# Attention outputs in one 316-column matmul per key tile, the two column sets added by VectorE

## The chip, the cores and the metric

The kernel runs on the eight NeuronCores of one Trainium2 chip. The cores do not talk to each other: each computes 128 of the 1024 token rows, and all run the same program. Each core has TensorE (PE, matrix products; results go to PSUM banks), VectorE (DVE), ScalarE (ACT), GpSimd (POOL) and SyncE (SP, which only issues DMAs here). The metric is the device time of the slowest core in microseconds (us). The kernel before takes 821.69 us (median of three runs, 820.65 to 822.65).

## The reference

One attention layer and one Conformer convolution layer, each followed by a SwiGLU feed-forward network (FFN), with LayerNorms between. The part that the change touches:

```python
def attend(blk):
    s = (einsum('bqhd,bkhd->bhqk', qn, k_nope) + einsum('bqhd,bkd->bhqk', qr, k_rope)) * scale
    p = softmax(s, axis=-1)
    return einsum('bhqk,bkhd->bqhd', p, v)        # 16 heads, v has 64 columns a head
o = ...; h = o @ w_o                              # then LayerNorm(alpha * x + h), FFN, ...
```

All is float32. SEQ is 1024, D_MODEL 1024, D_FF 2816.

## The kernel before

Every float32 product is made of products of two parts: a value rounded to the matmul's type (`_hi`) and the rest (`_lo`), so one logical product is three matmuls, hi x hi, hi x lo and lo x hi. ACT makes the high parts (a cast), DVE or POOL the low parts (a subtraction).

A core needs its 128 rows and 15 on either side for the convolution, so its query window has WIN = 158 columns. Keys and values are computed for all 1024 tokens. Attention goes by pairs of heads, i = 0 to 7, heads 2i and 2i+1. PE's order in one pair (after the setup) is: `keys(i+1)` (12 matmuls of 512 columns); `scores(2i)` (8 key tiles x 3 matmuls of 158 columns into three banks, `st_ps`); `outputs(2i-1)`; `scores(2i+1)`, with a `guard_scores` matmul of 512 columns after every second key tile; `values` (24 matmuls of 256 columns), with four more guard scores; `outputs(2i)`, in whose middle `turn_max` transposes the row maxima. The order is written out by hand; each engine has its own instruction stream, and they meet at semaphores.

`guard_scores` gives rough scores, from which DVE takes the row maxima (`maxima`, L1218), since the exponent needs a maximum before the exact scores exist. The guards alternate between two banks, so the third guard of a pair waits until DVE has read the first, and so on. The maxima then go through PE (`turn_max`, L543) and ACT into two extra rows of q (L892), for which `scores(2i+2)` waits.

`outputs(n, t)` (L579 to L581) adds, for key tile t of head n, three matmuls of 158 columns into bank 4: v_hi x p_hi, v_lo x p_hi and v_hi x p_lo. The stationary operand is v (128 key rows x 128 columns: 64 columns of v and 64 of ones, whose result is the softmax's denominator; v_lo has its 64 columns only), the moving operand is p. `divide(n)` on DVE then takes the reciprocal of rows 64 to 127 of the bank (L1233, o_rec) and multiplies rows 0 to 63 by it (L1234, o_f, semaphore o_done). PE may start the outputs of the next head when o_done says so. ACT splits p into p_hi (L908), POOL makes p_lo (L1478), then ACT and POOL split o_f (`split_outputs`).

After the last head PE waits for o_done of all 16 heads and goes on with the product by w_o (`rows_product`, L620 to L625: five matmuls of 512 columns per half chunk). Its weights arrive as chunks 0 to 7 (512 KB each) through a ring of six raw buffers: SP loads, ACT casts w_hi (L804), DVE (L1088) or POOL (L1435) subtracts w_lo, and a raw buffer is loaded again when its w_lo is made. DVE does w_lo of chunks 0, 1 and 3 between `divide(14)` and `divide(15)`; ACT casts chunks 4 to 7 after its part of the last `split_outputs`. Chunk 8 and later ones go into weight slots which the w_o product frees one by one. POOL asks for the LayerNorm rows `gb` (L1504) only after its part of chunks up to 11. `norm(0)` needs the w_o product and gb; the FFN follows.

Of the kernel before, what the change touches and what calls it, by code (L numbers as in the profile page):

```python
# [19 lines left out]
F32 = mybir.dt.float32  # L20
F32R = mybir.dt.float32r
I32 = mybir.dt.int32
ALU = mybir.AluOpType
# [3 lines left out]
P = 128  # L27
# [4 lines left out]
HEADS, NOPE, ROPE, VDIM = 16, 64, 32, 64  # L32
# [12 lines left out]
WIN = OWN + 2 * PAD  # L45
# [12 lines left out]
NT = SEQ // P  # L58
# [71 lines left out]
def trunk(nc, xT, x_tok, positions, mask, cols_in, rows_in, b_in, b_out, wd, uq, ukv, chunks, out):  # L130
    ctx = ExitStack()
    with ctx:
# [3 lines left out]
        def sem(name):  # L136
            return ctx.enter_context(nc.semaphore(name))
# [18 lines left out]
        def region(start_kb, *specs):  # L156

            got = []
            with ExitStack() as r:
                gaps[0] += 1  # L160
                if start_kb:
                    r.enter_context(nc.sbuf_tensor(f"gap{gaps[0]}", [P, start_kb * 256], F32))
                for name, shape, dt in specs:
                    got.append(r.enter_context(nc.sbuf_tensor(name, shape, dt)))
            return got
# [8 lines left out]

        V_BLOCKS, V_STEPS = 2 * NT * 4, 2 * QUADS
        [v_lo] = region(187, ("v_lo", [P, V_BLOCKS, VDIM], F32R))
        (k_hi, k_lo, v_hi, p_f, p_hi, p_lo, ukv_hi, ukv_lo, ckv_hi, ckv_lo, q_hi, q_lo) = region(
            24, ("k_hi", [P, 2, 2, SEQ], F32R), ("k_lo", [P, 2, 2, SEQ], F32R),
            ("v_hi", [P, V_BLOCKS, P], F32R),
            ("p_f", [P, 2, NT, WIN], F32), ("p_hi", [P, 2, NT, WIN], F32R), ("p_lo", [P, 2, NT, WIN], F32R),  # L180
            ("ukv_hi", [P, 2, NKV, 4 * P], F32R), ("ukv_lo", [P, 2, NKV, 4 * P], F32R),
            ("ckv_hi", [P, NKV, SEQ], F32R), ("ckv_lo", [P, NKV, SEQ], F32R),
            ("q_hi", [P, HEADS, WIN], F32R), ("q_lo", [P, HEADS, WIN], F32R))
# [8 lines left out]
                   for n in ("pos_i", "ang", "turns", "cosv", "sinv", "absr")])  # L192
        cq_f, cq_hi, cq_lo = region(194, ("cq_f", [P, NQ, WIN], F32), ("cq_hi", [P, NQ, WIN], F32R),
                                    ("cq_lo", [P, NQ, WIN], F32R))
        act_hi, act_lo, act_h, o_f, o_rec = region(
            174, ("act_hi", [P, NK, P], F32R), ("act_lo", [P, NK, P], F32R), ("act_h", [P, NK, HSET], F32R),
            ("o_f", [P, 2, WIN], F32), ("o_rec", [P, 2, WIN], F32))

        slots_hi, slots_lo = [], []
        for s in range(SLOTS):  # L200
# [16 lines left out]
        bank = [ctx.enter_context(nc.psum_tensor(f"bank{i}", [P, HALF], F32)) for i in range(5)]  # L217
# [24 lines left out]
            "max_ps", "max_read", "max_done", "maxT_ps", "max_row"))  # L242
        s_ps, p_done, p_hi_done, p_lo_done = sem("s_ps"), sem("p_done"), sem("p_hi_done"), sem("p_lo_done")
        o_ps, o_done, oT_hi_done, oT_lo_done = sem("o_ps"), sem("o_done"), sem("oT_hi_done"), sem("oT_lo_done")
        used = sem("used")
        y_done, sum_ps, centred, sq_done, var_ps, var_done, rstd_done, diag_done, rstd_ps, scaled = (sem(n) for n in (
            "y_done", "sum_ps", "centred", "sq_done", "var_ps", "var_done", "rstd_done", "diag_done", "rstd_ps", "scaled"))
        act_hi_done, act_lo_done, act_zeros = sem("act_hi_done"), sem("act_lo_done"), sem("act_zeros")
# [10 lines left out]
        block = ctx.enter_context(nc.Block())  # L259
        halves = [slice(0, HALF), slice(HALF, SEQ)]  # L260
        tok = [slice(t * P, (t + 1) * P) for t in range(NT)]
        wide, own_cols = slice(0, WIN), slice(PAD, PAD + OWN)
# [133 lines left out]
        def _(pe):  # L396
            mm = nc.tensor.matmul
# [172 lines left out]
            def outputs(n, t):  # L570

                if t == 0:
                    pe.wait_ge(p_lo_done, n + 1)
                    pe.wait_ge(v_lo_done, 2 * (n // 4) + 2)
                    pe.wait_ge(zeros_done, 1)
                    if n:
                        pe.wait_ge(o_done, n)
                b, block = n % 2, 4 * (NT * (n // 4 % 2) + t) + n % 4
                mm(bank[4][:, wide], v_hi[:, block, :], p_hi[:, b, t, :], start=t == 0, stop=False)  # L579
                mm(bank[4][0:VDIM, wide], v_lo[:, block, :], p_hi[:, b, t, :], start=False, stop=False)  # L580
                ins = mm(bank[4][:, wide], v_hi[:, block, :], p_lo[:, b, t, :], start=False, stop=t == NT - 1)  # L581
                if t == NT - 1:
                    ins.then_inc(o_ps, 1)

# [133 lines left out]
                    pe.wait_ge(hid_lo_done, hid_before(g0) + f // 2 + 1)  # L718
                return ready

            pe.wait_ge(o_done, HEADS)
            rows_product(WO_CHUNK, NK, act_hi, act_lo, act_h, lambda k: pe.wait_ge(oT_lo_done, k + 1))
            turn_norm(0)
            groups(0, GROUPS, act_ready(0))
# [47 lines left out]
        def _(act):  # L772
# [131 lines left out]
            def split_probs(n):  # L904
                act.wait_ge(p_done, n + 1)
                if n >= 2:
                    act.wait_ge(o_ps, n - 1)
                copy(p_hi[:, n % 2], p_f[:, n % 2]).then_inc(p_hi_done, 1)  # L908

            def split_outputs(i):  # L910
                act.wait_ge(o_done, 2 * i + 2)
# [156 lines left out]
        def _(v):  # L1068
            V = nc.vector
# [3 lines left out]
            def link(ins):  # L1073

                own_steps[0] += 1
                ins.then_inc(dve_steps, 1)
                v.wait_ge(dve_steps, own_steps[0])
# [149 lines left out]
            def divide(n):  # L1227

                i, j = divmod(n, 2)
                v.wait_ge(o_ps, n + 1)  # L1230
                if n >= 4 and j == 0:
                    v.wait_ge(oT_lo_done, i - 1)
                link(V.reciprocal(o_rec[0:VDIM, j, :], bank[4][VDIM:P, wide]))  # L1233
                tt(o_f[VDIM * j:VDIM * (j + 1), i % 2, :], bank[4][0:VDIM, wide], o_rec[0:VDIM, j, :], ALU.mult  # L1234
                   ).then_inc(o_done, 1)

            split_keys(0)
# [185 lines left out]
        def _(pool):  # L1423
# [50 lines left out]
            def split_probs(n):  # L1474
                pool.wait_ge(p_hi_done, n + 1)
                if n >= 2:
                    pool.wait_ge(o_ps, n - 1)
                G.tensor_tensor(p_lo[:, n % 2], p_f[:, n % 2], p_hi[:, n % 2], sub).then_inc(p_lo_done, 1)  # L1478

            def split_outputs(i):  # L1480
                pool.wait_ge(oT_hi_done, i + 1)
# [178 lines left out]
```

## Time and profile before

The profiled execution has a span of 823.9 us on its slowest core (core 7), from the first instruction to the last; the page shows no time around it, and the median of the timed runs is 821.7, 2.2 us lower.

| | |
|---|---|
| time, median of three runs | 821.69 us |
| profiled span, all cores | 809.3 to 823.9 us |
| PE busy | 654.2 us (79%), 3292 matmuls |
| DVE, ACT, POOL busy | 518.1 (63%), 374.5 (45%), 320.9 us (39%) |
| chain that ended last | PE 39%, DVE 29%, DMA 14%, issue 7%, ACT 6%, POOL 4% |
| HBM read | 104.99 MB, 128 GB/s over the span |
| attention | about 142 to 326 us |

Busy time is the union of the instructions' durations. A matmul's duration contains its way through the array, which overlaps with the next one's, so what a matmul costs in a dense stretch is the distance between two starts, not its duration. The granted clock is given as a share of 2.4 GHz: 1.00 is 2.4 GHz and 0.50 is 1.2 GHz.

### The profile page before, as it was taken

What the parts mean: (1) busy time and instruction counts of PE and PEld (TensorE: products, weight loads), DVE (VectorE), ACT (ScalarE), POOL (GpSimd) and SP (SyncE); (2) the same over time, 40 slices, a digit from 0 to 9 for tenths busy, and PEclk for the clock granted to TensorE, in tenths of its full rate; (3) what the DMA queues carried; (4) which work ended last, traced back from release to release, by engine and by line L of the source; (5) the groups of instructions that cost most, each with busy time, mean ns of one, the idle gap of its engine ahead of it and who ended that gap; (6) DMA issues with size and microseconds to landing.
All of it is one profiled execution on the core that took longest, in us unless ns stands there. A gap on an engine that the chain in (4) does not pass through costs nothing.

```text
span 823.9 us, 8850 instructions; the slowest of 8 cores (809.3 to 823.9 us)
## 1 busy us (share of the span) xinstructions
PE 654.2 (79%) x3292; PEld 536.3 (65%) x3292; DVE 518.1 (63%) x665; ACT 374.5 (45%) x598; POOL 320.9 (39%) x234
## 2 busy tenths in 40 slices
PE   2798673799999998959988949968855866977595
PEld 2688572688999987647766637746645855755484
DVE  5505687446667745467676656444599976776674
ACT  4722135154545424427544455433356244656551
POOL 4322535133433333325332444304789323344351
PEclk9795555779999955869999968888978877899788
DMA  6531130000000002916655549805441015888880
GB/s 185 182 105 40 51 103 25 12 15 27 26 1 2 1 1 100 286 55 208 200 190 199 196 145 300 297 1 182 136 167 52 1 29 211 274 294 265 280 271 36
DMA packets 29844, 106.09 MB, mean 129 GB/s; under 512 B 3404, under 2 KB 3660, under 8 KB 29674
## 3 DMA queue, kind: packets, MB, share of 16 engines
q1 hardware_dynamic: 28362, 99.76, 36.8%
q0 software_dynamic: 1440, 5.77, 2.0%
q8 instruction: 26, 0.43, 0.2%
q14 instruction: 16, 0.13, 0.0%
HBM read 104.99 MB, written 0.52 MB: 128 GB/s over the span
## 4 chain that ended last, share of the span: by engine, by line
PE 39%; DVE 29%; DMA 14%; issue 7%; ACT 6%; POOL 4%; SPq 0%; POOLq 0%; ACTq 0%; DVEq 0%
DMA raw<-chunks 12%; DVE w_lo L1088 8%; DVE conv L1364 4%; PE bank L620 3%; PE bank L401 3%; PE bank L621 3%; PE bank L402 3%; PE bank L403 3%; PE bank L622 3%; PE st_ps L403 3%; PE st_ps L402 2%; PE st_ps L401 2%; POOL w_lo L1435 2%; PE bank L538 2%; DVE diags L1375 2%
## 5 line engine op out<-in xcount | busy, mean ns | idle before, releaser
L804 ACT CAST w_hi<-raw 128x1024 fp32r<-128x1024 f32 x164 | 169.2, 1051 | 147.0 <-DMA raw<-chunks 124.8
L1088 DVE TENSOR_TENSOR w_lo<-raw,w_hi 128x1024 fp32r<-128x1024 f32 x110 | 203.3, 1892 | 25.4 <-ACT w_hi L804 25.2
L1435 POOL TENSOR_TENSOR w_lo<-raw,w_hi 128x1024 fp32r<-128x1024 f32 x54 | 135.6, 2514 | 101.7 <-ACT w_hi L804 98.9
L620 PE MATMUL bank<-w_hi,act_hi 128*128 128x512 f32 x240 | 102.5, 427 | 26.2 <-DVE w_lo L1088 12.7
L621 PE MATMUL bank<-w_lo,act_hi 128*128 128x512 f32 x240 | 99.2, 413 | 0.0
L622 PE MATMUL bank<-w_hi,act_lo 128*128 128x512 f32 x240 | 97.8, 407 | 0.0
L620 PEld LDWEIGHTS bank<-w_hi,act_hi 128*128 128x128 f32 x240 | 48.2, 201 | 47.2 <-issue 22.8
L1478 POOL TENSOR_TENSOR p_lo<-p_f,p_hi 128x1264 fp32r<-128x1264 f32 x16 | 46.2, 2887 | 81.4 <-ACT p_hi L908 81.4
L622 PEld LDWEIGHTS bank<-w_hi,act_lo 128*128 128x128 f32 x240 | 48.2, 201 | 11.0
L621 PEld LDWEIGHTS bank<-w_lo,act_hi 128*128 128x128 f32 x240 | 48.5, 202 | 9.0
L1218 DVE TENSOR_REDUCE tile_max<-bank 128x1 f32<-128x512 f32 (+1 forms) x64 | 42.1, 683 | 15.7 <-PE bank L538 15.4
L625 PE MATMUL bank<-w_lo,act_h 128*64 128x512 f32 x120 | 47.7, 397 | 0.0
L624 PE MATMUL bank<-w_hi,act_h 128*64 128x512 f32 x120 | 47.6, 397 | 0.0
L739 PE MATMUL bank<-glu,diags 128*128 128x128 f32 x248 | 31.8, 295 | 18.8 <-DVE diags L1375 18.8
L739 PEld LDWEIGHTS bank<-glu,diags 128*128 128x128 f32 x248 | 31.2, 210 | 19.1 <-issue 18.8
L1335 DVE TENSOR_TENSOR gate<-bank,gate 128x256 f32<-128x256 f32 x22 | 9.3, 424 | 52.6 <-ACT gate L992 52.5
L579 PE MATMUL bank<-p_hi,v_hi 128*128 128x158 f32 x128 | 39.9, 312 | 1.7 <-DVE o_f L1234 1.7
L581 PE MATMUL bank<-p_lo,v_hi 128*128 128x158 f32 x128 | 39.7, 310 | 0.0
L1520 POOL TENSOR_TENSOR gate_h<-gate_h,up_h 30x256 f32<-30x256 f32 x11 | 9.6, 874 | 76.2 <-ACT gate_h L996 76.2
L401 PE MATMUL st_ps<-q_hi,k_hi 98*128 98x158 f32 x128 | 37.8, 295 | 1.8 <-ACT p_f L902 1.8
L538 PE MATMUL bank<-k_hi,q_hi 96*128 96x512 f32 (+1 forms) x64 | 28.3, 453 | 13.5 <-ACT k_hi L878 12.6
L402 PE MATMUL st_ps<-q_lo,k_hi 98*128 98x158 f32 x128 | 38.8, 303 | 0.0
(254 smaller groups left out, 1608.9 us busy)
## 6 DMA issues: line engine op xcount, KB each, us to landing
raw<-chunks SPq DMA_DIRECT2D x164, 512.0 KB, 5.6
raw<-xT SPq DMA_DIRECT2D x8, 512.0 KB, 5.5
gb<-rows_in POOLq DMA_DIRECT2D x8, 512.0 KB, 6.3
raw<-uq SPq DMA_DIRECT2D x8, 384.0 KB, 4.6
raw<-wd SPq DMA_DIRECT2D x8, 352.0 KB, 6.7
raw<-ukv SPq DMA_DIRECT2D x4, 512.0 KB, 3.3
bin_b<-b_in POOLq DMA_DIRECT2D x1, 1024.0 KB, 6.4
res<-x_tok SPq DMA_DIRECT2D x1, 512.0 KB, 3.5
```

Of the source, the lines that this page charges most:

```text
L401: mm(dst, a_hi, b_hi, start=start, stop=False)
L402: mm(dst, a_hi, b_lo, start=False, stop=False)
L403: return mm(dst, a_lo, b_hi, start=False, stop=stop)
L620: mm(main, a_hi, w_hi, start=start, stop=False)
L621: mm(main, a_hi, w_lo, start=False, stop=False)
L622: ins = mm(main, a_lo, w_hi, start=False, stop=stop)
L624: mm(halo, a_h, w_hi, start=start, stop=False)
L625: ins = mm(halo, a_h, w_lo, start=False, stop=stop)
L739: ins = mm(block_bank[c][:, 0:OWN], diags[:, c % 2, j, :], glu[:, b, j:j + OWN], start=j == 0, stop=j == TAPS - 1)
L804: ins = copy(h, r)
L1088: ins = tt(l, r, h, sub)
L1435: ins = G.tensor_tensor(l, r, h, sub)
```

## The change

For each key tile the p_hi and p_lo columns now lie side by side in one tile, `p_split[:, b, t, 0 or 1, :]`. One matmul of 316 columns multiplies v_hi by both; the second matmul adds v_lo x p_hi into the first 158 columns. Bank 4 then holds two column sets, and a new DVE instruction adds them into SBUF (L1235 of the changed kernel, o_sum, semaphore o_folded). The reciprocal and the multiplication read o_sum. PE waits for o_folded of the head before instead of o_done. The wait for o_done of all heads ahead of the w_o product is gone; the product still waits chunk by chunk for oT_lo_done.

```diff
-                        pe.wait_ge(o_done, n)
+                        pe.wait_ge(o_folded, n)
                 b, block = n % 2, 4 * (NT * (n // 4 % 2) + t) + n % 4
-                mm(bank[4][:, wide], v_hi[:, block, :], p_hi[:, b, t, :], start=t == 0, stop=False)
-                mm(bank[4][0:VDIM, wide], v_lo[:, block, :], p_hi[:, b, t, :], start=False, stop=False)
-                ins = mm(bank[4][:, wide], v_hi[:, block, :], p_lo[:, b, t, :], start=False, stop=t == NT - 1)
+                mm(bank[4][:, 0:2 * WIN], v_hi[:, block, :], p_split[:, b, t].rearrange("p s n -> p (s n)"),
+                   start=t == 0, stop=False, skip_group_check=True)
+                ins = mm(bank[4][0:VDIM, wide], v_lo[:, block, :], p_split[:, b, t, 0, :], start=False,
+                         stop=t == NT - 1, skip_group_check=True)
...
-            pe.wait_ge(o_done, HEADS)
             rows_product(WO_CHUNK, NK, act_hi, act_lo, act_h, lambda k: pe.wait_ge(oT_lo_done, k + 1))
...
-                copy(p_hi[:, n % 2], p_f[:, n % 2]).then_inc(p_hi_done, 1)
+                copy(p_split[:, n % 2, :, 0, :], p_f[:, n % 2]).then_inc(p_hi_done, 1)
...
-                link(V.reciprocal(o_rec[0:VDIM, j, :], bank[4][VDIM:P, wide]))
-                tt(o_f[VDIM * j:VDIM * (j + 1), i % 2, :], bank[4][0:VDIM, wide], o_rec[0:VDIM, j, :], ALU.mult
+                if n:
+                    v.wait_ge(o_done, n)
+                V.tensor_reduce(o_sum[:], bank[4][:, 0:2 * WIN].rearrange("p (s n) -> p n s", s=2),
+                                axis=mybir.AxisListType.X, op=ALU.add).then_inc(o_folded, 1)
+                v.wait_ge(o_folded, n + 1)
+                link(V.reciprocal(o_rec[0:VDIM, :], o_sum[VDIM:P, :]))
+                tt(o_f[VDIM * j:VDIM * (j + 1), i % 2, :], o_sum[0:VDIM, :], o_rec[0:VDIM, :], ALU.mult
                    ).then_inc(o_done, 1)
...
-                G.tensor_tensor(p_lo[:, n % 2], p_f[:, n % 2], p_hi[:, n % 2], sub).then_inc(p_lo_done, 1)
+                G.tensor_tensor(p_split[:, n % 2, :, 1, :], p_f[:, n % 2], p_split[:, n % 2, :, 0, :], sub).then_inc(p_lo_done, 1)
```

TensorE from the last outputs into the w_o product, with the semaphores that an instruction waits for, before:

```order
L579 MATMUL bank<-p_hi,v_hi 128x158
L580 MATMUL bank<-p_hi,v_lo 64x158
L581 MATMUL bank<-p_lo,v_hi 128x158
L620 MATMUL bank<-w_hi,act_hi 128x512 [waits oT_lo_done,lo_dve,o_done]
L621 MATMUL bank<-w_lo,act_hi 128x512
```

and now:

```order
L579 MATMUL bank<-p_split,v_hi 128x316
L581 MATMUL bank<-p_split,v_lo 64x158
L621 MATMUL bank<-w_hi,act_hi 128x512 [waits oT_lo_done,lo_dve]
L622 MATMUL bank<-w_lo,act_hi 128x512
```

Two matmuls stand where three stood, and the first one of the w_o product no longer names o_done. (The changed file's line numbers are one or more higher from there on.)

VectorE in the middle of a pair of heads, between the low part of the keys and the first maxima (bank is bank 4 for o_sum and o_rec, the guards' banks for tile_max), before:

```order
L1202 TENSOR_TENSOR k_lo<-bank,k_hi 64x512 x3
L1233 RECIPROCAL o_rec<-bank 64x158 [waits o_ps]
L1234 TENSOR_TENSOR o_f<-bank,o_rec 64x158 [waits dve_steps]
L1218 TENSOR_REDUCE tile_max<-bank 128x1 [waits max_ps] x2
```

and now:

```order
L1202 TENSOR_TENSOR k_lo<-bank,k_hi 64x512 x3
L1235 TENSOR_REDUCE o_sum<-bank 128x158 [waits o_done,o_ps]
L1238 RECIPROCAL o_rec<-o_sum 64x158 [waits o_folded]
L1239 TENSOR_TENSOR o_f<-o_sum,o_rec 64x158 [waits dve_steps]
L1218 TENSOR_REDUCE tile_max<-bank 128x1 [waits max_ps] x2
```

One instruction is added ahead of the reciprocal, and the maxima stand behind it. Nothing else changes its place on any engine.

## Rows read from the trace of the kernel before

**Rows 1.** Windows, core 7: stretch, its length, each engine's busy us (instructions), clock, DMA.

```profile
63.60:128.20 64.60, 48.30 (x208) 44.96 (x208) 47.50 (x82) 17.86 (x29) 27.91 (x15) 0.50 0.22 70
179.60:292.10 112.50, 108.53 (x845) 100.36 (x843) 77.93 (x121) 54.89 (x98) 42.82 (x26) 1.00 0.03 10
288.80:292.20 3.40, 2.76 (x14) 1.51 (x13) 3.22 (x7) 2.16 (x5) 1.53 (x3) 1.00 0.00 0
292.30:326.40 34.10, 29.67 (x147) 28.70 (x147) 14.50 (x15) 9.99 (x15) 11.61 (x7) 0.50 0.09 26
326.40:329.70 3.30, 3.19 (x8) 2.30 (x9) 1.28 (x2) 3.21 (x5) 1.43 (x3) 0.50 1.00 377
329.80:334.80 5.00, 5.00 (x24) 3.54 (x23) 5.00 (x2) 3.16 (x3) 3.99 (x2) 1.00 0.89 293
```

**Rows 2.** Timeline, PE, pair 2: start us, duration, engine, line, stationary shape, columns.

```profile
208.87 0.28 PE L579 MATMUL bank<-p_hi,v_hi 128*128 128x158 f32 x1
208.98 0.24 PE L580 MATMUL bank<-p_hi,v_lo 128*64 128x158 f32 x1
209.05 0.28 PE L581 MATMUL bank<-p_lo,v_hi 128*128 128x158 f32 x1
209.17 0.27 PE L579 MATMUL bank<-p_hi,v_hi 128*128 128x158 f32 x1
211.25 0.28 PE L401 MATMUL st_ps<-q_hi,k_hi 98*128 98x158 f32 x1
```

**Rows 3.** Timeline, PE, the same pair later.

```profile
213.75 0.40 PE L538 MATMUL bank<-k_hi,q_hi 96*30 96x512 f32 x1
...
220.67 0.27 PE L543 MATMUL bank<-ident,row_max 128*2 128x128 f32 x1 [0.68 <-DVE row_max L1224]
...
222.52 0.40 PE L402 MATMUL bank<-ckv_lo,ukv_hi 128*128 128x512 f32 x1
222.75 0.39 PE L403 MATMUL bank<-ckv_hi,ukv_lo 128*128 128x512 f32 x1
```

**Rows 4.** Timeline, DVE, the same pair.

```profile
208.59 2.59 DVE L1202 TENSOR_TENSOR k_lo<-bank,k_hi 64x512 fp32r<-64x512 f32 x4 [3.47 <-ACT k_hi L878]
211.45 1.15 DVE L1233 RECIPROCAL o_rec<-bank 64x158 f32<-64x158 f32 x1 [0.26 <-PE bank L581]
212.63 0.32 DVE L1234 TENSOR_TENSOR o_f<-bank,o_rec 64x158 f32<-64x158 f32 x1
212.98 1.89 DVE L1218 TENSOR_REDUCE tile_max<-bank 128x1 f32<-128x512 f32 x3
```

**Rows 5.** Timeline, ACT, the same pair.

```profile
209.93 0.43 ACT L902 ACTIVATE p_f<-st_ps 128x316 f32<-128x316 f32 x1
```

**Rows 6.** Timeline, PE, last pair of heads and after it.

```profile
303.73 0.42 PE L579 MATMUL bank<-p_hi,v_hi 128*128 128x158 f32 x1
303.94 0.34 PE L580 MATMUL bank<-p_hi,v_lo 128*64 128x158 f32 x1
304.07 0.42 PE L581 MATMUL bank<-p_lo,v_hi 128*128 128x158 f32 x1
304.29 0.42 PE L579 MATMUL bank<-p_hi,v_hi 128*128 128x158 f32 x1
...
319.69 0.47 PE L579 MATMUL bank<-p_hi,v_hi 128*128 128x158 f32 x1 [1.68 <-DVE o_f L1234]
...
326.51 0.79 PE L620 MATMUL bank<-w_hi,act_hi 128*128 128x512 f32 x1 [2.08 <-DVE o_f L1234]
```

**Rows 7.** Timeline, POOL and DVE, the end of attention.

```profile
316.38 2.87 POOL L1478 TENSOR_TENSOR p_lo<-p_f,p_hi 128x1264 fp32r<-128x1264 f32 x1 [0.48 <-ACT p_hi L908]
...
319.47 5.45 DVE L1088 TENSOR_TENSOR w_lo<-raw,w_hi 128x1024 fp32r<-128x1024 f32 x3
324.96 1.15 DVE L1233 RECIPROCAL o_rec<-bank 64x158 f32<-64x158 f32 x1
```

**Rows 8.** Chain of waits that ended last: start us, length, what.

```profile
342.08 9.44 DMA gb<-rows_in
```

More of the change, by code:

```diff
@@ L176, in trunk @@
         [v_lo] = region(187, ("v_lo", [P, V_BLOCKS, VDIM], F32R))
-        (k_hi, k_lo, v_hi, p_f, p_hi, p_lo, ukv_hi, ukv_lo, ckv_hi, ckv_lo, q_hi, q_lo) = region(
+        (k_hi, k_lo, v_hi, p_f, p_split, ukv_hi, ukv_lo, ckv_hi, ckv_lo, q_hi, q_lo) = region(
             24, ("k_hi", [P, 2, 2, SEQ], F32R), ("k_lo", [P, 2, 2, SEQ], F32R),
             ("v_hi", [P, V_BLOCKS, P], F32R),
-            ("p_f", [P, 2, NT, WIN], F32), ("p_hi", [P, 2, NT, WIN], F32R), ("p_lo", [P, 2, NT, WIN], F32R),
+            ("p_f", [P, 2, NT, WIN], F32), ("p_split", [P, 2, NT, 2, WIN], F32R),
             ("ukv_hi", [P, 2, NKV, 4 * P], F32R), ("ukv_lo", [P, 2, NKV, 4 * P], F32R),
@@ L194, in trunk @@
                                     ("cq_lo", [P, NQ, WIN], F32R))
-        act_hi, act_lo, act_h, o_f, o_rec = region(
+        act_hi, act_lo, act_h, o_f, o_sum, o_rec = region(
             174, ("act_hi", [P, NK, P], F32R), ("act_lo", [P, NK, P], F32R), ("act_h", [P, NK, HSET], F32R),
-            ("o_f", [P, 2, WIN], F32), ("o_rec", [P, 2, WIN], F32))
+            ("o_f", [P, 2, WIN], F32), ("o_sum", [P, WIN], F32), ("o_rec", [P, WIN], F32))
         slots_hi, slots_lo = [], []
@@ L244, in trunk @@
         o_ps, o_done, oT_hi_done, oT_lo_done = sem("o_ps"), sem("o_done"), sem("oT_hi_done"), sem("oT_lo_done")
-        used = sem("used")
+        used, o_folded = sem("used"), sem("o_folded")
         y_done, sum_ps, centred, sq_done, var_ps, var_done, rstd_done, diag_done, rstd_ps, scaled = (sem(n) for n in (
```

## The prediction

> **What bounds the kernel now.** I read the page first: PE is busy 79% of the span and holds 39% of the chain that ended last, so time taken off PE counts where nothing else waits. Then the windows over attention [rows 1]: from 179.6 to 292.1 us PE has the full clock and hardly a hole (108.5 busy of 112.5), from 292.3 to 326.4 it has half the clock. So I need the cost of a matmul at both clocks, which the timeline of PE gives, and the instructions that PE meets, from the timelines of the other engines.
>
> At full clock one key tile of outputs takes 0.30 us, from 208.87 to 209.17 [rows 2]: 0.11 to the next start where the next stationary operand has 128 columns and is loaded behind another one of 128, 0.07 around the 64-column v_lo. A matmul of 512 columns takes 0.23 [rows 3], so 158 columns alone would need only about 0.07 (158/512 x 0.23): the 0.11 is the load of 128 stationary columns. At half clock a key tile takes 0.56 (303.73 to 304.29): 0.21, 0.13 and 0.22 [rows 6]. There the 0.13 is 158 columns at 1.2 GHz, and 0.21 again the load.
>
> **The change part by part.**
>
> *The matmuls.* 128 steps (16 heads x 8 tiles) go from three matmuls to two. The 316 columns need 316/512 x 0.23 = 0.14 us at full clock, and the 64-column load is hidden under them; v_lo's 158 columns need 0.07, and the 128-column load behind them starts with them. A step takes 0.21 to 0.22, not 0.30: 0.085 less, 0.68 a head. Bounds: no less than 0.18 (one load of 0.11 and 0.07), no more than 0.30. At half clock 316 columns need 0.26 and v_lo 0.13: 0.395, not 0.56, 1.3 us less a head.
>
> The Trainium skill, "TensorE: Matmul & The Clock Gate", section "Back-to-back issue gap", has a rule that speaks against this gain: a matmul of N columns costs N/2.4 + 2.5 ns warm. By it a step would take 0.205 us before and 0.203 after, since the columns are the same 474. The trace disagrees, with 0.30 [rows 2]; what would follow stands among the rivals.
>
> *The fold.* DVE gets 16 additions of 316 elements into 158, out of PSUM. There is no such row. By DVE's own rows, 158 elements take 0.32 and three maxima over 512 elements 1.89, 0.63 each [rows 4]; 316 lie between, at 0.46 by a straight line. Bounds: 0.32, and 1.15, what the reciprocal takes for 158. I take 0.48, since it stands alone and is an addition like its neighbours. The reciprocal stays at 1.15; the product reads SBUF alone, perhaps 0.05 faster.
>
> *A pair of heads at full clock.* Does PE's gain reach the end of the pair? First half: outputs(2i-1) ends 0.68 earlier. scores(2i+1) follows at 211.25 [rows 2] and needs the exponentials, done at 210.36 [rows 5], so it can start at 210.57. But DVE finishes k_lo only at 211.18 [rows 4]. The division, which began at 211.45, begins at 211.20, and with the fold the division takes 2.0 and not 1.5, so the first maximum starts at about 213.2 instead of 212.98. The third guard score waits for it to end, 0.7 later, and goes at 213.95 instead of 213.75 [rows 3]. The 0.68 is lost and 0.2 more: from here the pair is 0.2 late. Second half: the first four steps of outputs(2i) are 0.34 faster, but turn_max behind them waits for the maxima (0.68 idle, [rows 3]), so this is lost as well. The last four steps keep their 0.34. Sum: -0.14 a pair. Queued behind the waiting guard are the rest of the scores and all of PE; nothing on ACT or POOL is waited for there, as p_hi and p_lo of a head are made half a pair ahead of their use.
>
> Pair 0 has no first half: -0.34. Pairs 1 to 6 give 6 x -0.14 = -0.85, and pair 6 ends at half clock, -0.3 more. scores(14) starts 1.5 earlier.
>
> *The last pair.* It has no guards, so PE keeps what it gains. outputs(13) -1.3. Now the clock. From 292.3 to 326.4 it stays at half through 158-column matmuls whose loads leave gaps between the columns; so it did from 63.6 to 128.2, over 64 us of such matmuls. It rose at 329.7, after 3.2 us of 512-column matmuls back to back [rows 1]. The new outputs(13) is 3.2 us in which the columns follow each other without such gaps. I expect the clock to rise at about its end. Then scores(15), 24 matmuls, goes from 0.213 to 0.111 each: -2.45; outputs(14) from 8 x 0.56 to 8 x 0.215: -2.75. p_lo(15) is late by nothing but scores(15), and ends at 319.25 - 5.2 = 314.0 [rows 7]. outputs(15), which began at 319.69 [rows 6], begins at 314.1; PE has stood idle for 4 us, so at half clock again: 3.2 us, to 317.3. The wait for the fold of head 14 is covered by that for p_lo.
>
> *The w_o product.* It started at 326.51, released by o_f of the last head [rows 6]. That wait is removed. What is late next is w_lo of chunk 0, which DVE has by then: its three w_lo of 5.45 us [rows 7] start after the division of head 14, at about 312. So PE goes on at 317.3, 9.2 us earlier.
>
> *What is given back.* norm(0) needs gb, whose transfer ends the chain at 351.5 [rows 8]. POOL asks for it after chunk 11, whose raw buffer is free after w_lo of chunk 5, and this one stands behind split_outputs(7) and so behind the last division. That division waits on DVE for the three w_lo (324.96, [rows 7]): 312 + 5.45 = 317.5, ends 6.9 earlier than before. So gb comes between 6.9 and 9.2 us earlier, and I take 8.0. The FFN and all behind it start from the same state, 8.0 earlier.
>
> Sum: outputs(15) starts 5.6 earlier (319.69 to 314.1) and is 1.3 shorter, the removed wait gives 2.3 (outputs(15) ended at 319.69 + 4.5 = 324.2, the w_o product began at 326.51): 9.2, of which gb takes back 1.2: 8.0. Profiled execution 823.9 - 8.0 = 815.9; against the median of the runs, which is 2.2 lower, 821.7 - 8.0 = **813.7**.
>
> **The rivals.**
>
> 1. *The clock does not rise inside the last pair.* Then scores(15) and outputs(14) keep half clock. scores(14) -1.5, outputs(13) -1.3, p_lo(15) at 316.45, outputs(15) to 319.7, the w_o product 6.8 earlier; the last division ends 3.4 earlier, gb 3.4 to 6.8: 5.2, so 816.5. For it: the bursts are only 3.2 us long with 5 us of scores between them.
>
> 2. *The fold costs the pairs more.* With 1.15 instead of 0.48 the third guard is 0.67 later in each of six pairs: +4.0, so 817.7. At 0.69 it is +1.2. For it: the two halves are read 158 elements apart. Against: all DVE rows here go by element count.
>
> 3. *Slower: the clock falls in the middle of attention.* It fell at 292.2, after a stretch in which PE waited between guard scores for the maxima (14 matmuls in 3.4 us, where the whole stretch at full clock has 845 in 112.5, 25 in as long) [rows 1]. The change makes PE wait about 0.9 us for the third guard, where it did not wait before, and about 1.0 instead of 0.68 at turn_max. If the clock falls there, values, guards, outputs and keys up to the next rise run at half: 24 x 0.1, 4 x 0.2, 8 x 0.18 and part of 12 x 0.2 for their columns at half the rate, some 5 us a pair. Two pairs cancel the gain; all of pairs 1 to 5 give +25 - 8 = +17: 839. Against: the values and keys that surround the waits are dense, and turn_max's wait of 0.68 never cost the clock in 112 us.
>
> 4. *Columns alone count.* If a step gained nothing (0.30 stays), the pairs would lose 0.2 each, +1.2; outputs(15) would start 0.4 earlier, and the w_o product without its wait 2.3 earlier; with the last division 0.5 later nearly all is given back at gb: 821.5. By the skill's rule above this is what happens; rows 2 and 6 say no.
>
> **How the numbers follow.** Forecast 0.46; rival 1 0.25; rival 2 0.12; rival 3 0.07; rival 4 and other ways in which the gain is given back later 0.10. The forecast's own range is 811.5 to 815.5 (gb 6.9 to 9.2 earlier, and 1 us either way for the pairs). The range of 8 in 10 takes in rivals 1 and 2: 810.5 to 818.5. A measurement of this kernel can tell about 0.2% (1.6 us) from no change. Faster by more: the forecast, rivals 1 and 2 and a part of the rest, 0.87. Within it: 0.05. Slower: rival 3 and a little, 0.08.
>
> **What would show it.** Steps of 0.21 to 0.22 from one L579 to the next in pair 2; L1235 at 0.48; a wait of L538 for tile_max of 0.8 to 0.9 us in each pair; turn_max's wait at 1.0; pairs of 18.65 instead of 18.8 us; the clock at 1.00 for scores(15) (24 starts 0.11 apart); L621 right behind the last L581, with chunk 0 ready; gb landing at about 343.5. I am wrong if a pair takes more than 19.3 us or the clock reads 0.50 between 190 and 285, or if the w_o product starts early but norm(0) does not.

## The result and the profile after: slower by 1.25%

The changed kernel takes **832.45 us** (median of four, 830.31 to 833.71) beside 822.17 for the kernel before in the same comparison (820.65 to 823.34): a ratio of 1.0125 with a 95% interval of 1.0102 to 1.0149. I had forecast 813.7 with a range of 810.5 to 818.5, so both the side and the range were wrong. In some executions of any kernel the cores of one die are granted a lower clock and take some per cent longer; the ratios leave these out, the medians and the ranges in brackets here and below do not.

Four stretches, cut at rows of PE that both kernels have, show where the time went. They are means over the 8 cores of each profiled execution, in us:

| | pairs: 2nd to 8th turn_max | last pair: 8th turn_max to first w_o matmul | w_o product and norm(0): to the first matmul of FFN 0 | the rest: from there to the end |
|---|---|---|---|---|
| before | 112.8 | 30.7 | 34.0 | 459.8 |
| after | 126.7 | 24.5 | 37.3 | 458.0 |
| forecast | 112.0 | 22.3 | 35.2 | 459.8 |

(The forecast's row is its own sum: six pairs of -0.14; the w_o product 9.2 earlier, 0.85 of it from those pairs; 1.2 given back. The table leaves out what lies ahead of the 2nd turn_max: 181.3 us before and 179.1 after in the mean, but from 176.7 to 183.5 on single cores, so I read nothing from it.) The last pair did gain, 6.1 us of the forecast 8.4, and the stretch of the first norm took 3.3 of them back. But six pairs, in which I had expected to gain 0.85, lost 13.9, and that decides.

One ordinary pair of the profile after (core 3, the slowest) shows how. First the timeline of VectorE, with start, duration, engine, line, operation and operands, and the idle time ahead in brackets; it answers to [rows 4]:

```profile
231.91 2.59 DVE L1202 TENSOR_TENSOR k_lo<-bank,k_hi 64x512 fp32r<-64x512 f32 x4 [2.96 <-ACT k_hi L878]
234.53 0.49 DVE L1235 TENSOR_REDUCE o_sum<-bank 128x158 f32<-128x316 f32 x1
235.06 1.14 DVE L1238 RECIPROCAL o_rec<-o_sum 64x158 f32<-64x158 f32 x1
236.23 1.64 DVE L1239 TENSOR_TENSOR o_f<-o_sum,o_rec 64x158 f32<-64x158 f32 x1
237.89 1.88 DVE L1218 TENSOR_REDUCE tile_max<-bank 128x1 f32<-128x512 f32 x3
```

and of GpSimd in the same stretch:

```profile
235.03 2.65 POOL L1483 TENSOR_TENSOR p_split<-p_f,p_split 128x1264 fp32r<-128x1264 f32 x1 [6.43 <-ACT p_split L908]
```

The addition starts right behind k_lo and takes 0.49, as forecast. The reciprocal takes 1.14, as before. The product takes **1.64 us instead of 0.32**. It starts while GpSimd's p_lo runs and ends (237.87) 0.19 after GpSimd does (237.68); so it goes in all six of these pairs, 1.63 to 1.64 each time. The same instruction half a pair earlier, with GpSimd idle beside it, takes what it took before:

```profile
228.63 0.32 DVE L1239 TENSOR_TENSOR o_f<-o_sum,o_rec 64x158 f32<-64x158 f32 x1
```

So the maxima start 3.36 us behind the addition's start, where I had 2.0. The timeline of PE in that pair, which answers to [rows 3], shows what waits for them and what it brings:

```profile
238.64 0.41 PE L538 MATMUL bank<-k_hi,q_hi 96*30 96x512 f32 x1 [1.78 <-DVE tile_max L1218]
...
239.88 0.28 PE L402 MATMUL bank<-ukv_lo,ckv_hi 128*128 128x256 f32 x1
240.00 0.36 PE L403 MATMUL bank<-ukv_hi,ckv_lo 128*128 128x256 f32 x1
240.16 0.42 PE L401 MATMUL bank<-ukv_hi,ckv_hi 128*128 128x256 f32 x1
240.38 0.42 PE L402 MATMUL bank<-ukv_lo,ckv_hi 128*128 128x256 f32 x1
...
246.26 0.27 PE L543 MATMUL bank<-ident,row_max 128*2 128x128 f32 x1
```

The third guard score waits 1.78 us, and 1.4 us after PE resumes, the 256-column matmuls between the guards go from 0.12 apart to 0.22: the clock has fallen. The windows of the same core show the wait and the fall (columns as in [rows 1]):

```profile
225.30:234.50 9.20, 9.16 (x65) 8.39 (x66) 5.72 (x9) 5.52 (x10) 2.39 (x1) 1.00 0.17 59
236.90:238.60 1.70, 0.00 (x0) 0.00 (x0) 1.67 (x3) 0.00 (x0) 0.78 (x1) 1.00 0.00 0
240.00:243.40 3.40, 3.40 (x17) 3.21 (x16) 1.55 (x3) 2.46 (x5) 1.53 (x3) 0.51 0.00 0
243.50:246.30 2.80, 2.77 (x22) 2.39 (x20) 2.04 (x6) 1.07 (x2) 1.70 (x1) 1.00 0.02 6
```

PE has no matmul at all for 1.7 us, then 3.4 us of dense work at half clock (0.51), then full clock again. All ordinary pairs of all cores take 20.9 to 21.0 us against 18.8 before. Every core also has one such pair of 22.3 to 22.5 (core 4 has two), in which the half clock lasts longer (core 3: 216.2 to 222.8), and the last of the six is 20.0 to 20.8.

The outputs' key tile, which answers to [rows 2], takes 0.25 to 0.26 us from one L579 to the next:

```profile
209.93 0.23 PE L581 MATMUL bank<-p_split,v_lo 128*64 128x158 f32 x1
210.00 0.35 PE L579 MATMUL bank<-p_split,v_hi 128*128 128x316 f32 x1
210.18 0.23 PE L581 MATMUL bank<-p_split,v_lo 128*64 128x158 f32 x1
210.25 0.35 PE L579 MATMUL bank<-p_split,v_hi 128*128 128x316 f32 x1
```

That is less than 0.30, but 0.07 + 0.18 and not 0.07 + 0.14. The weight loads of the same stretch (PEld) say why:

```profile
210.18 0.19 PEld L579 LDWEIGHTS bank<-p_split,v_hi 128*128 128x128 f32 x1
210.29 0.14 PEld L581 LDWEIGHTS bank<-p_split,v_lo 128*64 128x64 f32 x1
210.44 0.19 PEld L579 LDWEIGHTS bank<-p_split,v_hi 128*128 128x128 f32 x1
```

v_hi's load starts only when v_lo's matmul does (210.18), v_lo's 0.11 later. So 0.11 of load stands ahead of 0.14 of columns.

Behind attention, the w_o product now starts right behind the last output, without the wait of [rows 6]:

```profile
334.01 0.33 PE L581 MATMUL bank<-p_split,v_lo 128*64 128x158 f32 x1
334.14 0.71 PE L621 MATMUL bank<-w_hi,act_hi 128*128 128x512 f32 x1
```

and the first norm stands still until gb lands, which in [rows 8] ended the chain just as well:

```profile
356.44 0.15 DVE L1287 TENSOR_SCALAR mean_var<-mean_var 128x1 f32<-128x1 f32 x1
360.85 1.42 DVE L1290 SCALAR_TENSOR_TENSOR res<-res,mean_var,gb 128x512 f32<-128x512 f32 x2 [4.26 <-DMA gb<-rows_in]
```

### The profile page after: what moved, and what is told of

It is laid out like the page before. It is cut to its first block, busy times and chain, and to the rows that moved or that the text cites. A ratio compares the mean times of both kernels' runs of the same rounds, so it can differ in the third digit from the quotient of the medians.

```text
span 831.4 us, 8619 instructions; the slowest of 8 cores (819.1 to 831.4 us)
## 1 busy us (share of the span) xinstructions
PE 650.7 (78%) x3164; PEld 529.1 (64%) x3164; DVE 517.8 (62%) x681; ACT 374.7 (45%) x598; POOL 325.0 (39%) x234
## 4 chain that ended last, share of the span: by engine, by line
DVE 31%; PE 31%; DMA 16%; ACT 9%; issue 6%; POOL 5%; SPq 0%; POOLq 0%; ACTq 0%; DVEq 0%
DMA raw<-chunks 14%; DVE w_lo L1088 7%; DVE conv L1369 4%; POOL w_lo L1440 3%; PE bank L401 3%; PE bank L621 3%; PE bank L402 3%; PE bank L403 3%; PE bank L622 2%; PE bank L623 2%; PE bank L538 2%; PE bank L579 2%; DVE diags L1380 2%; DVE k_lo L1202 2%; ACT k_hi L878 2%
## 5 line engine op out<-in xcount | busy, mean ns | idle before, releaser
L1088 DVE TENSOR_TENSOR w_lo<-raw,w_hi 128x1024 fp32r<-128x1024 f32 x110 | 191.9, 1786 | 20.7 <-ACT w_hi L804 20.3
L1440 POOL TENSOR_TENSOR w_lo<-raw,w_hi 128x1024 fp32r<-128x1024 f32 x54 | 142.0, 2632 | 100.2 <-ACT w_hi L804 97.5
L1483 POOL TENSOR_TENSOR p_split<-p_f,p_split 128x1264 fp32r<-128x1264 f32 x16 | 42.5, 2656 | 81.5 <-ACT p_split L908 81.5
L538 PE MATMUL bank<-k_hi,q_hi 96*128 96x512 f32 (+1 forms) x64 | 31.5, 507 | 23.1 <-ACT k_hi L878 11.6
L739 PE MATMUL bank<-glu,diags 128*128 128x128 f32 x248 | 31.8, 295 | 18.8 <-DVE diags L1380 18.6
L739 PEld LDWEIGHTS bank<-glu,diags 128*128 128x128 f32 x248 | 31.3, 211 | 19.1 <-issue 18.8
L579 PE MATMUL bank<-p_split,v_hi 128*128 128x316 f32 x128 | 41.0, 390 | 1.9 <-POOL p_split L1483 1.9
L403 PE MATMUL st_ps<-q_hi,k_lo 98*128 98x158 f32 x128 | 39.2, 306 | 0.0
```

Source lines behind the costliest of these rows:

```text
L403: return mm(dst, a_lo, b_hi, start=False, stop=stop)
L538: mm(bank[2 + h][0:rows, :], q_hi[0:QK, 2 * i + j, qs], k_hi[0:QK, i % 2, j, halves[h]], start=True, stop=True).then_inc(max_ps, 1)
L579: mm(bank[4][:, 0:2 * WIN], v_hi[:, block, :], p_split[:, b, t].rearrange("p s n -> p (s n)"), start=t == 0, stop=False, skip_group_check= ...
L739: ins = mm(block_bank[c][:, 0:OWN], diags[:, c % 2, j, :], glu[:, b, j:j + OWN], start=j == 0, stop=j == TAPS - 1)
L1088: ins = tt(l, r, h, sub)
L1440: ins = G.tensor_tensor(l, r, h, sub)
```

## The experiments

Four theories were left by this profile. **A**: the product reads both operands from SBUF and is held by GpSimd; the maxima and the third guard score are late by it, and the idle PE loses the clock. **B**: the addition is what the pairs can't carry. **C**: the wide matmul is. **D**: the removed wait for the last division does harm at the end. The kernel before ran on the same chip beside each batch: medians of 824.6, 823.1 and 823.6 us for experiments 1 to 4, 5 to 8 and 9 to 12.

**1. The sum stays in PSUM.** The addition writes to free columns of the same bank, so the product has one operand in SBUF, as before. PE then waits for the product and not for the addition.

```diff
+        o_sum = bank[4][:, 2 * WIN:3 * WIN]
-                        pe.wait_ge(o_folded, n)
+                        pe.wait_ge(o_done, n)
```

> The changed kernel with o_sum in bank 4 of PSUM (columns 316 to 473) instead of SBUF; the product then reads one operand from PSUM. (PE waits for o_done again, since it may not write the bank while VectorE reads it; that wait is long over when PE comes to it.) Theory A, the product that reads both operands from SBUF stands still until GpSimd's p_lo is done: the 16 products are all back at 0.32 us, the third guard waits about 0.5 us and not 1.8, the clock stays at 1.00 in the pairs, a pair takes 18.7 to 18.9 us, the time is 817 to 821. Theory B, the added instruction itself or its place makes PE late: products of 0.32 or not, the pair stays near 21 us and the time at 830 or more. Theory C, the clock falls for another reason (the denser outputs): products 0.32, but 0.50 in each pair and about 19.8 us a pair, 825 to 828.

Measured: **818.74 us** (818.14 to 821.40), ratio 0.9946 (0.9922 to 0.997): faster than before. The timelines of core 7 in one pair: VectorE, then GpSimd, then the third guard on PE:

```profile
209.94 0.50 DVE L1237 TENSOR_REDUCE bank<-bank 128x158 f32<-128x316 f32 x1
210.48 1.15 DVE L1240 RECIPROCAL o_rec<-bank 64x158 f32<-64x158 f32 x1
211.66 0.32 DVE L1241 TENSOR_TENSOR o_f<-bank,o_rec 64x158 f32<-64x158 f32 x1
212.00 1.88 DVE L1220 TENSOR_REDUCE tile_max<-bank 128x1 f32<-128x512 f32 x3
```

```profile
210.44 2.66 POOL L1485 TENSOR_TENSOR p_split<-p_f,p_split 128x1264 fp32r<-128x1264 f32 x1 [9.82 <-ACT p_split L910]
```

```profile
212.75 0.41 PE L540 MATMUL bank<-k_hi,q_hi 96*30 96x512 f32 x1 [0.48 <-DVE tile_max L1220]
```

0.32 beside the same p_lo, 0.48 of wait, pairs of 18.70 on every core at clock 1.00. Theory A holds for the first of its steps; the addition is still there, so B falls as the cause of the loss.

**2. Three matmuls, the addition kept.** The wide matmul is cut into two of 158 columns that write the two column sets; all else is as in the changed kernel. (The sum of this kernel is not complete. I take it that the first key tile's hi products are what is missing, which no run shows; the matmuls and their columns are as many as in the kernel before.)

```diff
-                mm(bank[4][:, 0:2 * WIN], v_hi[:, block, :], p_split[:, b, t].rearrange("p s n -> p (s n)"), ...)
+                mm(bank[4][:, wide], v_hi[:, block, :], p_split[:, b, t, 0, :], ...)
...
+                ins = mm(bank[4][:, WIN:2 * WIN], v_hi[:, block, :], p_split[:, b, t, 1, :], ...)
```

> The changed kernel with three matmuls of 158 columns a key tile as before, written into the two column sets, and the addition kept: the wide matmul alone is undone. Theory A: the six products next to p_lo still take 1.3 to 1.6 us, a pair 20.9 to 21.2 us, the time 832 to 837 (the outputs are 0.04 us a tile slower, which shows in the second half of a pair and in the last pair). Rival, the wide matmul is what costs (its timing or what it does to the clock): the pair falls back to 18.8 to 19.2 us and the time to 822 to 825.

Measured: 840.98 us (838.9 to 862.95), ratio 1.0202 (1.0161 to 1.0244). Here too the product is held (1.40 us at 214.51 on core 0, GpSimd until 215.72), the third guard waits 1.40, and the pairs take 21.1. C falls: without the wide matmul the loss stays and grows (ratio 1.0202 against 1.0125, some 6 us).

**3. The wide matmul, no addition.** The division reads the first column set in the bank, so v_hi × p_lo is missing from the output.

```diff
-                V.tensor_reduce(o_sum[:], bank[4][:, 0:2 * WIN].rearrange(...), ...).then_inc(o_folded, 1)
+                link(V.reciprocal(o_rec[0:VDIM, :], bank[4][VDIM:P, wide]))
```

> The changed kernel with the wide matmul but no addition: reciprocal and product read the first column set in the bank, and v_hi x p_lo is left out of the output. Theory A: products 0.32, no wait of guards for maxima, the clock at 1.00, and PE's own gain shows: 0.045 us x 4 tiles and 0.34 at the third guard, a pair 18.2 to 18.5 us, the time 814 to 818. Rival, the wide matmul costs: pair of 19 us or more and the time over 822.

Measured: 817.46 us (815.9 to 832.9), ratio 0.9921 (0.9897 to 0.9946); pairs of 18.06, read from cores 2, 3, 6 and 7, whose clock was 1.00 there (the other four were granted 0.81). Against experiment 1 that is 0.64 a pair for the addition, or 3.8 over six pairs, though the medians are only 1.3 apart. My 0.48 for the instruction was right, and its price in a pair is a little above it.

**4. The kernel before, without the last wait.** Only `pe.wait_ge(o_done, HEADS)` is removed.

> The kernel before without PE's wait for o_done of all 16 heads ahead of the w_o product, and nothing else. If norm(0) hangs on the gb rows, which GpSimd asks for behind the last division: the w_o product starts 2.3 us earlier and ends earlier, gb lands when it did, the time is 821 to 822.5, no difference. Rival, norm(0) hangs on the w_o product: 819.5 to 820.5.

Measured: 823.56 us, ratio 0.9992 (0.9964 to 1.002). The w_o product starts 2.3 us sooner after the eighth turn_max (28.4 against 30.7), and 2.1 of it are gone at the first norm (36.1 against 34.0). D falls: the wait removed neither harms nor helps by itself.

**5. The product behind the maxima.** The sum stays in SBUF, but for head 2i-1 only the addition stands ahead of the maxima. The reciprocal and the product, and that pair's output splits on ScalarE and GpSimd, move behind them.

```diff
                 if i:
-                    divide(2 * i - 1)
+                    fold(2 * i - 1)
                 if more:
                     maxima(i + 1)
                     if i + 2 < V_STEPS:
                         split_values(i + 2)
+                if i:
+                    divide(2 * i - 1)
+                fold(2 * i)
                 divide(2 * i)
```

> The changed kernel with the sum still in SBUF, but with VectorE's division of head 2i-1 cut in two: the addition stays ahead of the maxima of the next pair, the reciprocal and the product stand behind them and behind the value split; the split of that pair's outputs on ScalarE and GpSimd moves to the end of the pair with it. Theory A (what costs the time is that the product, two operands in SBUF beside GpSimd's p_lo, makes the maxima and with them the third guard score late): the maxima start right behind the addition, about 0.5 us after k_lo ends, instead of 3.4 us after the addition starts; the third guard does not wait for tile_max, the clock reads 1.00 from 190 to 290 us, pairs take 18.3 to 18.7 us, the median is 814 to 819. Rival B (the addition itself, or the wide matmul, costs the pairs): they keep 20 us or more and the median 828 or more. Rival C (GpSimd is made late by the same collision): p_lo would still hold the product, now off the path, and pairs would be 18.8 to 19.5.

Measured: **816.5 us** (814.37 to 817.48), ratio 0.9902 (0.9867 to 0.9938), pairs of 17.88. The timelines of VectorE, then of GpSimd, on core 3:

```profile
207.80 0.49 DVE L1232 TENSOR_REDUCE o_sum<-bank 128x158 f32<-128x316 f32 x1
208.63 0.69 DVE L1218 TENSOR_REDUCE tile_max<-bank 128x1 f32<-128x512 f32 x1 [0.34 <-PE bank L538]
...
217.65 1.14 DVE L1241 RECIPROCAL o_rec<-o_sum 64x158 f32<-64x158 f32 x1
218.82 0.67 DVE L1242 TENSOR_TENSOR o_f<-o_sum,o_rec 64x158 f32<-64x158 f32 x1
```

```profile
216.91 2.40 POOL L1447 TENSOR_TENSOR ukv_lo<-raw,ukv_hi 128x1024 fp32r<-128x1024 f32 x1 [0.57 <-ACT ukv_hi L804]
```

Now the maxima wait for PE and not PE for them. The product meets another instruction of GpSimd and is held again (0.67), once more until 0.18 after GpSimd's end (219.31), and it costs nothing there. The pairs are 0.4 shorter than the least I had expected.

**6. Late maxima without the collision.** The kernel of experiment 1 with the reciprocal of each odd head done twice.

```diff
+                if j and n < HEADS - 2:
+                    link(V.reciprocal(o_rec[0:VDIM, :], o_sum[VDIM:P, :]))
                 link(V.reciprocal(o_rec[0:VDIM, :], o_sum[VDIM:P, :]))
```

> The kernel with the sum in PSUM (818.7 us, pairs of 18.70 us, clock 1.00, third guard waiting 0.48 us) and one thing added: VectorE does the reciprocal of heads 1, 3, ... 13 twice, 1.15 us more ahead of each pair's maxima; the product stays at 0.32 us beside GpSimd. Theory A (lateness of the maxima alone is what brings the half clock): the third guard waits about 1.65 us, the clock reads 0.50 in a part of each of pairs 1 to 6, the pairs take 20.5 to 21.2 us, the median is 829 to 834, like the changed kernel. Rival B (the lateness is only handed on, and the rest of the loss comes from the collision in SBUF itself): clock 1.00 throughout, pairs of 19.2 to 19.9 us, the median 822 to 826.

Measured: **833.8 us** (829.33 to 836.36), ratio 1.011 (1.0062 to 1.0157), pairs of 20.8, with one of 22.2 to 22.4 on seven of eight cores. The timelines of VectorE, then of PE, on core 2:

```profile
213.19 1.15 DVE L1242 RECIPROCAL o_rec<-bank 64x158 f32<-64x158 f32 x1
214.38 0.32 DVE L1243 TENSOR_TENSOR o_f<-bank,o_rec 64x158 f32<-64x158 f32 x1
```

```profile
215.47 0.61 PE L540 MATMUL bank<-k_hi,q_hi 96*30 96x512 f32 x1 [1.66 <-DVE tile_max L1220]
...
216.43 0.41 PE L403 MATMUL st_ps<-q_hi,k_hi 98*128 98x158 f32 x1
```

The windows of the same core show the clock of what follows that wait:

```profile
215.50:218.80 3.30, 3.30 (x15) 3.11 (x16) 1.87 (x3) 1.49 (x5) 0.00 (x0) 0.50 0.00 0
```

The product is 0.32, nothing collides, and the clock still falls behind a wait of 1.66. This is the second step of theory A by itself: 1.18 us of lateness, whatever makes it, brings back the pairs of the changed kernel. The changed kernel's wait is 0.12 longer and its pairs are 0.15 longer, so the collision costs about nothing beyond the time of that one product.

**7. The order of the outputs' matmuls.** In the kernel of experiment 1 every second key tile passes v_lo first, so that two wide matmuls follow each other.

```diff
+                if t % 2 == 0:
+                    both_parts()
                 ins = mm(bank[4][0:VDIM, wide], v_lo[:, block, :], p_split[:, b, t, 0, :], ...)
+                if t % 2:
+                    ins = both_parts()
```

> The kernel with the sum in PSUM, in which every second key tile of outputs passes v_lo's matmul ahead of the wide one, so that they alternate as wide, v_lo, v_lo, wide, wide, v_lo, ... Theory A (a step takes 0.255 us because the 128-column load of v_hi begins only with v_lo's matmul and its 0.11 us stand ahead of the wide matmul's 0.14 us of columns): every second load of v_hi is hidden under the other wide matmul, two tiles take about 0.47 us and not 0.51 (0.07 + 0.11 + 0.14 + 0.14), 0.16 us less for a head at full clock and 0.3 at half; pairs 18.6 to 18.7 since the first half of a pair is bound by k_lo, the median 817.5 to 818.7. Rival B (316 fp32r columns simply take 0.185 us): two tiles keep 0.51 us.

Measured: 818.24 us, ratio 0.9928 (0.99 to 0.9957). The timeline of PE on core 2 (x2 puts two instructions in one row):

```profile
203.35 0.48 PE L582 MATMUL bank<-p_split,v_hi 128*128 128x316 f32 x2
203.67 0.31 PE L588 MATMUL bank<-p_split,v_lo 128*64 128x158 f32 x2
203.81 0.49 PE L582 MATMUL bank<-p_split,v_hi 128*128 128x316 f32 x2
...
204.29 0.49 PE L582 MATMUL bank<-p_split,v_hi 128*128 128x316 f32 x2
```

Two tiles take 0.46 to 0.48 and not 0.51, as the sum with one load hidden says, and pairs take 18.63 instead of 18.70, while the third guard's wait grows from 0.48 to 0.61. The time itself cannot be told from experiment 1.

**8. gb asked for early.** In the kernel of experiment 1 GpSimd issues the two transfers of gb behind the last p_lo, ahead of its weight splits.

```diff
+            pool.wait_ge(s_ps, HEADS)
+            for i in range(2):
+                pool.dma_start(gb[:, i, :], rows_in[i:i + 1, :].to_broadcast([P, D])).then_inc(gb_in, 16)
             low(chunk_item(4))
             split_outputs(PAIRS - 1)
```

> The kernel with the sum in PSUM, in which GpSimd asks for the scale and offset rows of the first norm (gb) right behind the last p_lo and not behind the low parts of chunk 8 and the split of the last outputs. Theory A (the first norm is held by gb, as the trace shows with 5.7 us on core 7, and so a part of what attention gains is given back): norm(0) does not wait for gb, FFN 0 begins some 3 to 5 us earlier against its w_o product, the median is 814 to 816.5. Rival B (the weights of the FFN's first chunks land no earlier, and the gain is given back there): FFN 0's first matmul or the stream of chunks takes the place of gb, and the median stays at 818 to 819.

Measured: **812.58 us** (809.98 to 816.38), ratio 0.9873 (0.9828 to 0.9919). The norm follows its statistics without a wait (VectorE, core 3):

```profile
342.12 0.15 DVE L1289 TENSOR_SCALAR mean_var<-mean_var 128x1 f32<-128x1 f32 x1
342.19 1.40 DVE L1292 SCALAR_TENSOR_TENSOR res<-res,mean_var,gb 128x512 f32<-128x512 f32 x2
```

FFN 0 begins 31.4 us behind the w_o product instead of 36.8. What attention gains now stays.

**9 to 12. Combinations.** 

> The kernel before, three matmuls a key tile and no addition, with gb asked for behind the last p_lo. It tells how much of the gain of the gb edit belongs to the earlier end of attention. Theory A (in the kernel before, too, the chain that ended last goes over gb): FFN 0 begins 32 to 33 us behind the w_o product instead of 35, the median is 819.5 to 821. Rival B (in the kernel before gb and the w_o product end together): no change, 822 to 824.

The kernel before with gb early: 822.93 us, ratio 0.9996 (0.998 to 1.0012). FFN 0 begins 32.7 us behind the w_o product instead of 34.0, and no difference is left in the time.

> The kernel with the sum in PSUM together with both edits that helped it alone: GpSimd asks for gb behind the last p_lo, and the outputs' matmuls alternate (wide, v_lo, v_lo, wide). Theory A (the two are independent: 0.09 us a pair and 1 to 1.5 us in the last pairs from the order, 5 to 6 us from gb): the median is 1 to 2 us under that of the kernel with gb alone (812.6), 810.5 to 812. Rival B (without gb's wait the end is bound by the chunks of w_o and the FFN): no difference from gb alone, 812 to 813.5.

Sum in PSUM, gb early, alternating order: 813.04 us, ratio 0.9876 (0.9853 to 0.9899), the same as without the order. The order's 0.4 us in the pairs is too small for these runs.

> The kernel with the product behind the maxima (816.5 us, pairs of 17.88 us, sum in SBUF), with gb asked for behind the last p_lo. Theory A (gb holds the first norm here too): pairs stay at 17.88, FFN 0 begins 31 to 32 us behind the w_o product instead of 36 to 39, the median is 810 to 812. Rival B (the chunks bind instead): FFN 0 begins within 2 us of where it did, the median stays at 815 to 817.

Product behind the maxima, gb early: 809.87 us (808.64 to 811.24), ratio 0.9841 (0.9818 to 0.9864).

> The kernel with the product behind the maxima and gb early, and the alternating order of the outputs' matmuls (wide, v_lo, v_lo, wide) on top. Theory A (each step saves 0.02 us more, and the pair of 17.88 us follows PE in both halves now that the maxima start early): pairs of 17.7 to 17.8 us, the median 1 to 1.5 us under the same kernel without it, 809 to 811. Rival B (the first half of a pair is bound by k_lo on VectorE): pairs of 17.8 or more, the median within 1 us of it.

The same with the alternating order: **807.15 us** (804.17 to 824.75), ratio **0.9795** (0.9761 to 0.983), pairs of 17.67. Its whole interval lies below 1, so it beats both kernels. Against the kernel without the order the intervals overlap a little; the pairs are 0.21 shorter, three times what the order gave in experiment 7, where the maxima held PE. Its stages in the terms of the first table are 106.0, 22.5, 31.7 and 457.4.

## Why the prediction was wrong, step by step

- **The division on VectorE: this step failed.** I wrote that "the product reads SBUF alone, perhaps 0.05 faster". I had asked how long it takes and not what runs beside it: in the pair that the prediction walked through, in the kernel before, the product took 0.32 [rows 4], with one operand in PSUM, and GpSimd's p_lo ran beside it:

```profile
211.71 2.90 POOL L1478 TENSOR_TENSOR p_lo<-p_f,p_hi 128x1264 fp32r<-128x1264 f32 x1 [9.99 <-ACT p_hi L908]
```

  With both operands in SBUF the product took 1.64. Two copies of one instruction in one profile (228.63 and 236.23), and experiments 1 and 2, tie the loss to the operands and to GpSimd, and rule out the matmuls. The Trainium skill, "SBUF — State Buffer", section "Who interferes with whom", states it: a VectorE instruction with two SBUF inputs contends with a GpSimd instruction that reads SBUF, since its second input comes through a read port that the two engines share, and that port pair is an exclusive lock. The traces agree: the product ends 0.18 or 0.19 us after GpSimd's instruction (237.87 and 237.68, 219.49 and 219.31), and the reciprocal with one SBUF input keeps 1.14 beside it.
- **The pair: -0.14 became +2.1.** Against experiment 1 (18.70 a pair) the ordinary pair adds up: 1.32 for the product (1.64 - 0.32), and 0.92 from the third guard to turn_max (7.62 in core 3's pair, 238.64 to 246.26, against 6.70 there, 231.48 to 238.18). The 0.92 is what the half clock costs less the 0.62 that turn_max waited there and does not wait here. Sum 2.24 of 20.95 - 18.70 = 2.25. Without the collision my sum came near, 18.65 forecast and 18.70 measured, but partly by luck: from turn_max to the third guard I had 11.75 and experiment 1 has 12.00, from there to turn_max I had 6.92 and it has 6.70, and the two errors cancel.
- **Rival 3 is what happened, for a reason I did not have.** Its mechanism, the clock falling in the middle of attention because PE waits for the third guard, is in the windows above. I gave it 0.07 on the wait of 0.9 that my sum had. With 0.48 (experiment 1) the clock stayed at 1.00; behind 1.40, 1.66 and 1.78 it fell each time. Its price was too high: 5 us a pair, against 2.25, of which the clock's own share is 0.92, since the fall lasts 3.4 us and not the whole rest of the pair.
- **The step of a key tile: 0.255, not 0.215.** I wrote that the 128-column load behind v_lo "starts with" v_lo's columns, and then counted 0.14 + 0.07. But that load lasts 0.11 against 0.07 of columns, so the step is 0.14 + 0.11 = 0.25; at half clock 0.26 + 0.21 = 0.47, measured 0.478 (317.89 to 318.37). The numbers stood in [rows 2, 6]. The Trainium skill, "TensorE: Matmul & The Clock Gate", section "LDWEIGHTS (loading the stationary operand)", gives P/1.2 ns for P columns, 107 ns for 128, and the trace agrees with 0.11. Experiment 7 hides every second load and gets 0.23. Of the 0.085 a step, 0.045 came. Rival 4, by which nothing comes, falls with it: columns alone (474 in both) would have kept the step as it was. The rule of the Trainium skill that I set against the gain stands in the same page's section "Back-to-back issue gap" for one matmul by itself. For a stream of loads and matmuls that section says that both set the spacing, and the trace agrees: 0.255 a step, and 0.203 by the rule.
- **The fold: right, and rival 2 falls.** 0.49 to 0.50 us against 0.48, starting right behind k_lo; in the time of a pair it is 0.64 (experiment 1 against 3).
- **The last pair: in part.** The rise of the clock inside it, which I had put at 2.45 and 2.75 us, came on 3 of 8 cores after the change, on 3 of 8 in experiment 1 and on 6 of 8 in experiment 6: there the 24 matmuls of scores(15) took 2.7 to 2.9 us, elsewhere 5.1. Where it came, at the end of outputs(13) as forecast, experiment 1 has 22.1 us from turn_max to the w_o product, beside my 22.3; where not (rival 1), 24.8 to 25.6. That 22.1 is partly luck too. On core 7 outputs(15) began 19.4 behind turn_max, where I had 19.1, and took 2.7 and not 3.2: its first five key tiles still had the full clock, though PE had stood without a matmul for 3.51 us ahead of them, and I had half clock there. What makes one core rise and another not is open. In experiment 1 the four cores that still had the full clock behind the 8th turn_max (0, 1, 3 and 5) are all among the five without the rise.
- **What is given back: right in kind, too small.** I had 1.2; the third stretch is 3.3 longer. The chain of waits after the change takes the way I named, from the last division over a weight split and a chunk's transfer to gb (core 3):

```profile
336.28 0.84 DVE o_f L1239
...
339.53 2.52 POOL w_lo L1440
...
342.07 5.43 DMA raw<-chunks
...
347.52 1.06 ACT w_hi L804
...
348.65 2.42 POOL w_lo L1440
351.07 0.68 POOL gb L1509
...
351.75 9.08 DMA gb<-rows_in
```

- **The removed wait: right that it is worth nothing alone**; the w_o matmul stands right behind the last L581.

## What to carry to other kernels

When an operand moves from PSUM to SBUF, look at what GpSimd does in the same microseconds before costing the instruction: the same 158-element product took 0.32 or 1.64 us. Where TensorE waits for an engine's next result, here the maxima, keep ahead of that result only the work that frees a PSUM bank, here the addition, and put the rest behind; that was worth more than the choice of memory (pairs of 17.88 against 18.70). And a gain ahead of a transfer that is asked for in program order is in part handed back there until the request moves too: with gb early 6 us more stayed, without the gain it was worth nothing.

## What the runs showed of the hardware

- A VectorE product with both operands in SBUF, started while GpSimd worked on SBUF, ended 0.18 to 0.19 us after GpSimd's instruction did, be that 0.35, 1.1 or 1.3 us later than alone; with one operand in PSUM it took 0.32 beside the same instruction.
- 1.2 us more of waiting at one matmul a pair cost 2.1 us a pair, as TensorE's granted clock went to 0.50 for 3.3 us of dense work behind it (experiment 6 against 1).
- At full clock, two fp32r matmuls with 128 and 64 stationary columns in turn, 316 and 158 columns: 0.255 us a couple in one order, 0.235 with two of the same kind in turn.
- A reduction of 128 x 316 to 128 x 158 out of PSUM took 0.49 to 0.50 us, whether it wrote to SBUF or to PSUM.
